# Neighbourhood attention: denominator and gate inverted together on ACT, keys evicted by DVE

**Profile.** The page is one execution under the profiler, slowest core; times in us unless marked ns, Lnnn a source line. Parts: engine busy times, 40 slices in busy tenths (PEclk is TensorE's granted clock), DMA queues, the critical chain, the costliest instruction groups (busy, mean ns, idle before and its releaser), DMA issues.

```text
span 632.5 us, 11784 instructions; the slowest of 8 cores (628.4 to 632.5 us)
## 1 busy us (share of the span) xinstructions
PE 504.6 (80%) x3488; PEld 241.1 (38%) x3488; DVE 449.4 (71%) x773; ACT 416.3 (66%) x695; POOL 165.3 (26%) x140
## 2 busy tenths in 40 slices
PE   0789599988998767789999997557688998987890
PEld 0335244544444333344444443223334334333330
DVE  1223049898989985678888787457887888887574
ACT  2335468777877536578878885558877887874542
POOL 6000004122122140002111212001113446446476
PEclk9989889999999769999999998769899999998996
DMA  9999957731135591000000003800040221221324
GB/s 135 155 186 183 186 143 117 134 118 60 59 118 69 111 127 21 2 1 2 1 2 2 1 2 89 111 2 2 1 135 1 101 101 68 99 102 68 129 104 166
DMA packets 29806, 50.80 MB, mean 80 GB/s; under 512 B 1456, under 2 KB 23600, under 8 KB 29616
## 3 DMA queue, kind: packets, MB, share of 16 engines
q0 software_dynamic: 19808, 17.83, 21.0%
q1 hardware_dynamic: 9936, 32.22, 15.6%
HBM read 56.86 MB, written 8.39 MB: 103 GB/s over the span
## 4 chain that ended last, share of the span: by engine, by line
PE 35%; ACT 20%; DVE 16%; issue 14%; DMA 9%; POOL 3%; another core or an unknown queue 1%; DVEq 1%; ACTq 1%; POOLq 0%; SPq 0%
PE pr L228 13%; PE ps L228 11%; DMA xt<-xT 5%; PE pv L454 3%; ACT x L627 2%; ACT x L625 2%; DMA stg<-tab 2%; DVE y L870 2%; DVE p L805 2%; ACT sig L629 2%; ACT x L631 2%; ACT px L589 2%; DVE rb L813 2%; ACT lnb L709 2%; PE pv L302 2%
## 5 line engine op out<-in xcount | busy, mean ns | idle before, releaser
L228 PE MATMUL ps<-xt,w 128*128 128x512 bf16 x576 | 149.4, 406 | 0.0
L228 PE MATMUL pr<-xt,w 128*128 128x512 bf16 x384 | 93.5, 390 | 6.4 <-DMA w<-w_in 6.3
L228 PEld LDWEIGHTS ps<-xt,w 128*128 128x128 bf16 x576 | 57.3, 104 | 64.7 <-issue 16.6
L1089 POOL TENSOR_TENSOR rb<-tg,rb 128x512 f32<-128x512 f32 x16 | 28.9, 1808 | 188.8 <-DVE rb L813 188.8
L625 ACT ACTIVATE x<-ps,der 128x512 f32<-128x512 f32 x40 | 27.6, 690 | 69.2 <-PE ps L228 55.1
L1134 POOL TENSOR_TENSOR s<-yr,cm 128x384 bf16<-128x384 f32 x32 | 26.4, 826 | 141.1 <-DVE yr L944 141.1
L228 PE MATMUL pr<-w,xs 128*128 128x512 bf16 x160 | 38.5, 405 | 22.2 <-DMA w<-w_in 17.2
L813 DVE RECIPROCAL rb<-pv 128x256 f32<-128x256 f32 x32 | 55.8, 1746 | 0.0
L228 PEld LDWEIGHTS pr<-xt,w 128*128 128x128 bf16 x384 | 34.8, 99 | 48.5 <-issue 13.1
L1147 POOL TENSOR_TENSOR lnb<-lnb,lnp 128x1024 f32<-128x1024 f32 x15 | 35.3, 2352 | 67.6 <-ACT lnb L709 67.6
L589 ACT ACTIVATE px<-ps 128x928 f32<-128x928 f32 (+1 forms) x48 | 46.6, 971 | 7.6 <-PE ps L278 7.6
(11 more groups left out here) (124 smaller groups left out, 1041.8 us busy)
## 6 DMA issues: line engine op xcount, KB each, us to landing
stg<-tab SPq DMA_DIRECT2D x12, 896.0 KB, 5.8
w<-w_in POOLq DMA_DIRECT2D x8, 1024.0 KB, 15.4
lnb<-xN SPq DMA_DIRECT2D x16, 512.0 KB, 4.1
out<-lnb SPq DMA_DIRECT2D x15, 512.0 KB, 2.7
xt<-xT POOLq DMA_DIRECT2D x4, 1024.0 KB, 29.6
xt<-xT POOLq DMA_DIRECT2D x4, 512.0 KB, 11.9
w<-w_out POOLq DMA_DIRECT2D x2, 1024.0 KB, 13.9
vx<-vx SPq DMA_DIRECT2D x16, 120.0 KB
```

The lines of the kernel that those rows point to most:

```text
L228: ins = e.matmul(out, lhsT=lhs(k), rhs=rhs(k), start=(k == 0), stop=(k == 7))
L1089: e.tensor_tensor(out=RB[u % 2][:, :], in0=TG[u % 3][:, :], in1=RB[u % 2][:, :], op=ALU.mult).then_inc(S["gpr"], 1)
```

**Timings so far.**

| what | before |
|---|---|
| median of 3 runs | 634.49 us (633.9 to 636.19) |
| the profiled execution's own time | 634.09 us |
| its span on the slowest core (core 5) | 632.5 us |
| busy over the span: PE, DVE, ACT, POOL | 80%, 71%, 66%, 26% |
| busy from 125 to 145 us: PE, DVE, ACT, POOL | 18.23, 18.92, 16.75, 3.93 us of 20 |
| busy from 205 to 225 us: PE, DVE, ACT, POOL | 14.52, 18.29, 10.94, 5.25 us of 20; granted TensorE clock 0.83 |
| first exponentials of units 2 and 3 start at | 99.68, 108.56 us |
| first exponentials of units 12, 13, 14, 15 start at | 194.17, 201.91, 213.28, 222.82 us |
| last value product of unit 15 ends at | 232.4 us |
| ACT: key eviction (two of 128x512) and gate copy | 0.69 us for each 128x512 |
| DVE: product of gate's halves (L785); POOL: product with the inverse (L1089) | 1.29 us; 1.79 us, mean of each |
| recurrence's exponential and logarithm on ACT, 128x512 | 0.63 and 0.73 us |

**Reference program.**

```python
h = jnp.einsum('btd,de->bte', x, w_in) + b_in
q_a, k_a, v_a, g_a, q_h, z_fwd, z_bwd, i_h, g_h = jnp.split(h, split_at, axis=-1)
o_a = neighbourhood_attention(heads_a(q_a), heads_a(k_a), heads_a(v_a), rpb)
o_a = o_a * jax.nn.silu(g_a)
...
# inside neighbourhood_attention, for each block of 16 columns:
    s = jnp.einsum('brqhd,brakhd->bhrqak', q_blk, k_blk) * scale
    s = jnp.where(in_win, s + bias, -jnp.inf)
    p = jax.nn.softmax(s.reshape(B, H, rows, Q_BLOCK_W, kr * K_BLOCK_W), axis=-1)
    outs.append(jnp.einsum('bhrqak,brakhd->brqhd', p, v_blk))
...
# then a gated linear recurrence over (q_h, z_fwd, z_bwd, i_h, g_h), output projection, residual, LayerNorm
```

**Patch.** The gate's sigmoid is no longer computed through tanh. ACT computes exp(-g) (`egate`); DVE copies g out of PSUM (`gcopy`), forms S * (1 + exp(-g)) (`denom`) and N * g (`numer`), and multiplies the two at the end (`final`). The inverse of `denom` is exp(-log(.)) on ACT (`invert`), placed behind the next unit's first exponential. Both reciprocals on DVE and the product on GpSimd (`grr`) are gone. The keys' evictions (`kevac`) go from ACT to DVE. PE's value products wait for `denom` and `numer` of two units before, in place of `final`. GpSimd's loads at units 1 and 2 wait for value products in place of its own products.

```diff
@@ scalar
-            def tanh(u):
-                e.wait_ge(S["ag"], u + 1)
-                if u >= 3:
-                    e.wait_ge(S["gpr"], u - 2)
-                e.activation(out=TG[u % 3][:, :], in_=PR[gbank[u]][:, :], func=AF.Tanh, scale=0.5, bias=dc(D_HGA + u // 4)).then_inc(S["tnh"], 1)
-                if u > 0:
-                    e.wait_ge(S["vgt"], u)
-                e.activation(out=HG[:, :], in_=PR[gbank[u]][:, :], func=AF.Identity, scale=0.5, bias=dc(D_HGA + u // 4)).then_inc(S["agh"], 1)
+            def egate(u):
+                e.wait_ge(S["ag"], u + 1)
+                if u >= 2:
+                    e.wait_ge(S["vden"], u - 1)
+                e.activation(out=EG[u % 2][:, :], in_=PR[gbank[u]][:, :], func=AF.Exp, scale=-1.0, bias=dc(D_NGA + u // 4)).then_inc(S["aeg"], 1)
+
+            def invert(u):
+                e.wait_ge(S["vden"], u + 1)
+                e.activation(out=RB[u % 2][:, :], in_=RB[u % 2][:, :], func=AF.Ln).then_inc(S["aln"], 1)
+                e.wait_ge(S["aln"], u + 1)
+                e.activation(out=RB[u % 2][:, :], in_=RB[u % 2][:, :], func=AF.Exp, scale=-1.0).then_inc(S["arc"], 1)
...
-            for i in range(5):
-                kevac(0, i)
             qevac(0)
             for u in range(16):
                 hp, j = u // 4, u % 4
                 pexp(u, 0)
                 if u == 0:
-                    tanh(0)
-                for i in range(nk_of(u)):
-                    kevac(hp + 1, j + i)
+                    egate(0)
+                else:
+                    invert(u - 1)
                 pexp(u, 1)
...
                 if u < 15:
-                    tanh(u + 1)
+                    egate(u + 1)
...
                 fgate(z)
+                if z == 0:
+                    invert(15)
@@ vector
-            def recip(u, q):
...
-                e.reciprocal(out=RB[u % 2][:, c], in_=PV[u % 2][:, 1, c]).then_inc(S["rec"], 1)
+            def denom(u):
+                e.wait_ge(S["pv"], 3 * (u + 1))
+                e.wait_ge(S["aeg"], u + 1)
+                if u >= 2:
+                    e.wait_ge(S["fin"], u - 1)
+                e.scalar_tensor_tensor(out=RB[u % 2][:, :], in0=EG[u % 2][:, :], scalar=1.0, in1=PV[u % 2][:, 1, :],
+                                       op0=ALU.add, op1=ALU.mult).then_inc(S["vden"], 1)
+
+            def numer(u):
+                e.wait_ge(S["vhg"], u + 1)
+                e.tensor_tensor(out=HG[u % 2][:, :], in0=PV[u % 2][:, 0, :], in1=HG[u % 2][:, :], op=ALU.mult).then_inc(S["vnum"], 1)
...
             for u in range(16):
+                if u >= 1:
+                    denom(u - 1)
                 mult(u, 0)
                 if u == 0:
-                    gate(0)
-                if u >= 2:
-                    final(u - 2)
+                    gcopy(0)
+                for i in range(nk_of(u)):
+                    kevac(u // 4 + 1, u % 4 + i)
                 if u >= 1:
-                    recip(u - 1, 0)
+                    numer(u - 1)
                 mult(u, 1)
                 if u >= 1:
-                    recip(u - 1, 1)
+                    final(u - 1)
                 mult(u, 2)
                 if u < 15:
-                    gate(u + 1)
-
-            final(14)
-            recip(15, 0)
-            recip(15, 1)
+                    gcopy(u + 1)
+
+            denom(15)
+            numer(15)
@@ gpsimd
-            def grr(u):
-                e.wait_ge(S["rec"], 2 * (u + 1))
-                e.wait_ge(S["vgt"], u + 1)
-                e.tensor_tensor(out=RB[u % 2][:, :], in0=TG[u % 3][:, :], in1=RB[u % 2][:, :], op=ALU.mult).then_inc(S["gpr"], 1)
-
             for u in range(16):
 
                 if u == 1:
+                    e.wait_ge(S["pv"], 3)
                     loadx(0, 0, 256, "xg0l")
                     loadx(5, 256, 512, "xg5h")
                 if u == 2:
+                    e.wait_ge(S["pv"], 6)
                     e.wait_ge(S["av"], 20)
                     loadw(0, win, 3584, "wi")
...
-                if u < 15:
-                    grr(u)
-
-            grr(15)
```

More of the change, by code:

```diff
@@ L28 @@
 NCST = 456
-D_NZ, D_NG, D_HGA, D_LB, D_NOML, D_ONE, D_RE, D_LE, D_OML = 0, 8, 12, 16, 24, 32, 33, 34, 36
+D_NZ, D_NG, D_NGA, D_LB, D_NOML, D_ONE, D_RE, D_LE, D_OML = 0, 8, 12, 16, 24, 32, 33, 34, 36
 KT_Q = {0: (0, 4), 1: (0, 8), 2: (0, 12), 3: (5, 16), 4: (9, 20), 5: (13, 24), 6: (17, 28), 7: (21, 32), 8: (25, 32), 9: (29, 32)}
@@ L133, in build_nc @@
     tg_at = pos[0] + 4096
-    TG = [A(f"tg{i}", [128, 512], F32) for i in range(3)]
+    EG = [A(f"eg{i}", [128, 512], F32) for i in range(2)]
+    HG = [A("hg0", [128, 512], F32)]
     T16 = [A(f"t16{i}", [128, 2, TW], BF16) for i in range(2)]
@@ L139, in build_nc @@
     RB = [A(f"rb{i}", [128, 512], F32) for i in range(2)]
-    HG = A("hg", [128, 512], F32)
+    HG.append(A("hg1", [128, 512], F32))
     XS = [A(f"xs{i}", [128, 8, 2, 128], BF16, at=vt_at + 4096 * i) for i in range(3)]
@@ L186, in build_nc @@
              "ini ipool der lbe lbs lb1 lb2 "
-             "axs av ak aq ag sc pv kev qev tnh agh exa exb exc tabx vva vgt mula mulb mulc rec fin gpr "
+             "axs av ak aq ag sc pv kev qev aeg vhg exa exb exc tabx vva mula mulb mulc vden vnum aln arc fin "
              "pz pq pvh pg pT pA pKV pO pSS pY "
@@ L216, in _ @@
             nb = [0]
-            rel = [None, None]
+            rel = [(), ()]
             def ring():
@@ L221, in ring @@
                 nb[0] += 1
-                if rel[b] is not None:
-                    e.wait_ge(*rel[b])
+                for w in rel[b]:
+                    e.wait_ge(*w)
                 return b
@@ L236, in _ @@
                 block8(PR[b][:, :], lambda k: XS[t // 2 % 3][:, k, t % 2, :], lambda k: W[0][:, k, :], S["av"])
-                rel[b] = (S["vva"], t + 1)
+                rel[b] = ((S["vva"], t + 1),)
             nk = [0]
@@ L251, in kblk @@
                 nk[0] += 1
-                rel[b] = (S["kev"], nk[0])
+                rel[b] = ((S["kev"], nk[0]),)
             def cols(k, j):
@@ L259, in qblk @@
                 block8(PR[b][:, :], lambda k: W[2][:, k, (u // 4) * 128:(u // 4) * 128 + 128], lambda k: cols(k, JO[u % 4]), S["aq"])
-                rel[b] = (S["qev"], u + 1)
+                rel[b] = ((S["qev"], u + 1),)
             def gblk(u):
@@ L264, in gblk @@
                 block8(PR[b][:, :], lambda k: W[3][:, k, (u // 4) * 128:(u // 4) * 128 + 128], lambda k: cols(k, JO[u % 4]), S["ag"])
-                rel[b] = (S["agh"], u + 1)
+                rel[b] = ((S["vhg"], u + 1),)
             e.wait_ge(S["wk"], 16)
@@ L292, in values @@
                 if i == 0 and u >= 2:
-                    e.wait_ge(S["fin"], u - 1)
+                    e.wait_ge(S["vden"], u - 1)
+                    e.wait_ge(S["vnum"], u - 1)
                 c = 0
@@ L403, in tmat @@
                 if n == 0:
-                    e.wait_ge(S["fin"], 16)
+                    e.wait_ge(S["vden"], 16)
+                    e.wait_ge(S["vnum"], 16)
                 else:
@@ L546, in _ @@
             table(0, 1)
[L547 to L566, removed]
             def qevac(u):
@@ L661, in qevach @@
                 if z == 4:
-                    e.wait_ge(S["gpr"], 16)
+                    e.wait_ge(S["fin"], 16)
                 e.activation(out=QS[:, g - 1, h, :], in_=BQ, func=AF.Identity, bias=cc(C_QH + h)).then_inc(S["aqv"], 1)
@@ L767, in _ @@
             e.tensor_scalar(out=DER[:, D_NZ:D_NZ + 12], in0=CST[:, C_Z:C_Z + 12], scalar1=-1.0, scalar2=None, op0=ALU.mult)
-            e.tensor_scalar(out=DER[:, D_HGA:D_HGA + 4], in0=CST[:, C_GA:C_GA + 4], scalar1=0.5, scalar2=None, op0=ALU.mult).then_inc(S["ini"], 1)
+            e.tensor_scalar(out=DER[:, D_NGA:D_NGA + 4], in0=CST[:, C_GA:C_GA + 4], scalar1=-1.0, scalar2=None, op0=ALU.mult).then_inc(S["ini"], 1)
             e.wait_ge(S["lbe"], 1)
@@ L781, in _, with kevac, wins, gcopy @@
                 e.tensor_tensor(out=VX[:, c:c + 512], in0=PR[t % 2][:, :], in1=BVA[:, :], op=ALU.add).then_inc(S["vva"], 1)
[L783 to L786, removed]
+            nk = [0]
+            def kevac(hp, i):
+                nk[0] += 1
+                e.wait_ge(S["ak"], nk[0])
+                if i == 0 and hp >= 2:
+                    e.wait_ge(S["sc"], 12 * (hp - 1))
+                b = kbank[nk[0] - 1]
+                def wins(dst, r0, src, nr):
+                    for aa in range(2):
+                        ins = e.tensor_scalar(
+                            out=dst[:, 2 * aa:2 * aa + 2, r0 * 32:(r0 + nr) * 32].rearrange("p b (r c) -> p b r c", c=32),
+                            in0=bass.AP(PR[b], src + 24 * aa, [[512, 128], [8, 2], [64, nr], [1, 32]]), scalar1=cc(C_KA + hp),
+                            scalar2=None, op0=ALU.add)
+                    return ins
+                if i == 0:
+                    wins(KX[hp % 2], 0, 0, 4)
+                    wins(KX[hp % 2], 36, 256, 4).then_inc(S["kev"], 1)
+                else:
```

(34 more changed lines are left out.)

**Estimate beforehand.** With one key block DVE was taken as full, PE nearly so. Gains of 3.4, 2 and 5 us, called 10, less 1.5 for early loads and 0.5 for the last inversion, net 8: 626.5 us, range 620.5 to 632.5.

**Outcome.** Faster: a run takes 1.3% less time than it did.

The changed kernel takes 627.16 us (median of 4 runs) beside 634.81 us for the kernel before on the same chip; the ratio is 0.987, 95% interval 0.985 to 0.989. So it is faster by 1.3%, 7.7 us by the medians. One of the four executions took 649.0 us, in a slower state with a granted clock of 0.84 to 0.89 on one die in place of 0.94; such executions are left out of every ratio, and of the times given for the experiments. The profiled execution took 627.12 us, and its slowest core, core 1, 625.6 us.

The account below looks back on a forecast made before the run.

Parts of the forecast that it names:

- DVE is nearly full in a unit with one key block: Typical attention unit: DVE full, PE nearly so, PE standing only 0.76 us for DVE's last table product, behind a half reciprocal.
- from 8.4 to 7.1 us: DVE's work per unit with one key block after the change; 2.5 us less in units without keys.
- 0.4 us less of PE's wait in each unit with one key block: Last table product starts when its exponential lands, 0.4 us earlier; PE then waits 0.4 us; nine such units give 3.4 us.
- 2 us over the three units with two key blocks and their followers: Three units with two key blocks, with the units behind them, gain another 2 us, where PE stops waiting.
- six of nine parts of 3.4: Share of the 3.4 us gain forecast over nine units with one key block.
- 1.3 us for each of the four units without keys: Four units without keys, 38 us before, limited most by the reciprocals: 1.3 us gained each, 5 us together.
- 1.5 us for the input loads that GpSimd issues earlier: Loss: GpSimd's two input loads, issued some 8 us earlier than at 100.45 us, run into the table loads.
- The way to a slower kernel: Early loads delay two tables 3 to 4 us each, clock falls, inversion delays second exponentials 0.6 us: about 638 us; slower: 0.07.
- 0.5 us for the last inversion in the recurrence's way: Loss of 0.5 us: the last inversion stands in ACT's way at the start of the recurrence.
- The three gains as given: 3.4 us from nine one-key-block units, 2 us from two-key-block units and followers, 5 us from units without keys; forecast as 10.

**Why the prediction was right, and where it was off.**

The main cause of the outcome: two reciprocals of 1.75 us each stood in DVE's list in every attention unit (one head pair, one block of 16 columns), the second right ahead of the table product that PE waits for, and they are gone. It is shown by one kernel that has the inversion by logarithm and exponential on ACT and the keys still on ACT: 626.1 us beside 632.6 before. With the inversion as the one difference, put back on DVE as reciprocals, the kernel took 648.7 us beside 633.9.

- That DVE is nearly full in a unit with one key block, and that its reciprocals hold up PE: right. From 125 to 190 us of core 1, DVE was busy 59.7 us of 65 before and 56.3 after, PE 59.0 and 61.4. From unit 4 to unit 12 PE's waits for the last table product fell from 6.8 to 3.6 us in all, 3.2 of the 3.4 us that this stretch gained. With the reciprocals kept, a unit took 10.1 us of which DVE was busy 9.3: their place in the list counts, and not only their length.
- That the change takes DVE's work in such a unit from 8.4 to 7.1 us: in one such unit of each trace DVE was busy 8.34 us before and 7.35 us after. The terms as they are given (3.5 us of reciprocals off, three operations of 0.6 us and 1.3 us of keys on, the gate's product of 1.29 us off) make 6.7 us and not 7.1; the time forecast does not rest on it.
- That the keys on DVE are paid for by the reciprocals gone: implied by the count of DVE's list, and right. The keys moved alone made 651.3 us of 632.6; on top of the inversion they are worth about 1 us in the units that have keys, and too little to see in the whole.
- 0.4 us less of PE's wait in each unit with one key block, and 2 us over the three units with two key blocks and their followers: together nearly right, singly not, and the sum is right by luck. From unit 4 to unit 12 the stretch gained 3.4 us, where the terms gave 3.6 (six of nine parts of 3.4, two of three parts of 2). But the 0.4 us was read from a unit of 8.88 us, the third of a head pair, and the two such units of this stretch gained -0.07 and 0.20 us on core 1. The second ones gained 0.45 and 0.46, the units with two key blocks 0.15 and -0.06, and the two units behind a double one 1.14 us each. The 0.4 took a product of 1.13 us that starts when the exponential ends. A product that DVE waits for is recorded with 1.19 us and starts 0.17 us later (an exponential that ends at 173.57 us, its product at 173.74): that is 0.2 us of the 0.4. The kernel before had such a product too (1.19 us at 89.31 us on core 5), and it could have been read there.
- 1.3 us for each of the four units without keys, put to the reciprocals: the size came near, the cause only in part. The first three went from 27.1 to 22.8 us, and the fourth, up to its last value product, from 10.0 to 8.1 us: 6.2 us where the sum had 5. But the first of the four gained 0.5 us alone, the next two 2.2 and 1.7. Before, a weight load of GpSimd flew beside the last table load, ACT waited 0.6 to 2.7 us for the table, and TensorE's clock fell behind that (granted 0.80 in the third unit on core 1); after, ACT waits 0.3 us at most and the clock on core 1 is 1.00. On core 1 the first three gained 3.5 us: PE waits 5.8 us in them before and 3.6 after, and the lower clock had cost 1.3 us of matmul time. How much of this is the reciprocals' and how much the table's is open: no run moves that weight load alone. That reciprocals in DVE's list slow these units with no table late is shown: with them kept on DVE the three units took 29.4 us, and with the inversion on ACT 22.5 us.
- 1.5 us for the input loads that GpSimd issues earlier: the mechanism was right, and this is the term that was mis-sized. The stretch from unit 1 to unit 4 grew by 3.7 us. With the loads held back it came down to 27.9 us from 31.4, and the kernel took 622.4 us beside 632.6; with the loads alone moved in the kernel before, the stretch grew by 3.2 us, and the kernel took 636.6 us. I had counted one late table; it was 2.75 us late, and behind it TensorE, which had been busy 1.8 us of five, was granted 0.66 of its clock over the next five microseconds, so that the unit behind took 11.8 us in place of 10.2. These three units (two with one key block, one with two) were also to gain 1.4 us (two parts of nine of 3.4, one of three of 2); with the loads held they took 8.60, 8.67 and 10.21 us on core 1 against 8.65, 8.88 and 10.15 before, 0.2 us less in all.
- The way to a slower kernel (late tables, TensorE's clock falling in the gaps, and ACT's second exponential held up by 0.6 us in each unit behind the inversion): the first two came, in one place; the third did not, as PE never waited for an exponential from unit 4 to unit 12 and only 1.9 us from unit 12 to unit 15.
- 0.5 us for the last inversion in the recurrence's way: not seen. After it ACT still waits 1.5 us for PE on core 1. From the last value product to the end the two kernels take 399.7 and 399.5 us.
- ACT's table loads had no term. The trace of before has two of 1.28 us, on core 5 at 4.2 us and, between the recurrence's first exponential and logarithm, at 236.8 us. After has only the first. The Trainium skill says on the page ScalarE: Activation LUTs, section Table sets: the hidden batching unit, that exponential and tanh lie in one set and exponential and logarithm together in another. The trace agrees: with tanh gone the kernel never changes sets, and the 1.28 us load falls away. It is not seen in the time, by the 399.7 and 399.5 us above.
- The start, 1.4 us earlier by the means, has no term in the sum beyond the 0.4 us of the first unit. The first exponential of unit 1 lies between 84 and 92 us over the cores of the executions profiled, and PE waits before it for weights, 2.6 to 6.3 us by core, before and after. I leave it open.

The three gains as given add up to 10.4 us, not 10, so to 8.4 net where the forecast says 8. That 8 us was forecast and 7.7 measured owes much to cancelling: from unit 1 to unit 4 the kernel lost 3.7 us where the sum had about nothing, and the units without keys (1.2 us more than in the sum), the earlier start and the inversion that stood in nobody's way made most of it up.

**What to carry to other kernels.**

Price an operation by what stands behind it in its engine's list, not by its engine's busy time alone: where the reciprocals stayed on DVE, a half reciprocal and the final product stood ahead of the table product that PE waits for, and it started 1.5 us behind its exponential. When an engine that issues DMAs loses work, its transfers move too: look at what then flies at the same time. Here that went with 3.7 us lost in one stretch, where a wait that kept two loads and a weight load in their old place gave 3.5 us back, and with a table no longer late in another. Putting two inverses into one by logarithm and exponential paid here, where ACT had room and already used both functions.

A forecast that meets the total is to be checked stretch by stretch: here it met the total within 0.3 us, with one stretch off by 3.6 us.

**What the runs showed of the hardware.**

- DVE's reciprocal took 1.75 us for 128x256 f32, from PSUM and from SBUF alike: 6.8 ns for each of its 256 columns, where a product of 128x512 took 0.68 us, 1.3 ns a column.
- The gate's product on DVE, both operands in SBUF, took 0.69 us alone (at 84.11 us on core 5 before, with GpSimd idle), and 1.75 us beside a GpSimd product (at 189.94 us on core 1 of the kernel before with only the keys moved to DVE). The Trainium skill, page SBUF — State Buffer, section SBUF: two separate sides, says that a DVE operation with two SBUF inputs and a GpSimd operation that reads SBUF lock each other out. The trace agrees in the main: the product ends 0.54 us behind GpSimd's end (191.15 us), near the 0.69 us that it takes alone, after 1.2 us in which both are on record.
- ACT's logarithm and exponential in place took 0.63 us each for 128x512 f32, and DVE's copy of the same size out of PSUM 0.75 us.
- Of two table products 128x992 on DVE, one that ran straight behind another operation was recorded with 1.13 us, and one that had waited for its exponential with 1.19 us, starting 0.17 us behind the exponential's end.
- A table load of 896 KB was on its way until ACT could use it at 208.96 us, 7.3 us behind its issue, when a weight load had been issued 5.6 us ahead of it; with the weight load 12.2 us ahead, ACT used it 5.5 us behind its issue without a wait.
